# The last two expert slots gathered half by half, fillers on TensorE, and the expert sum in two banks

**Trace summary.** One profiled execution on the slowest core, in us unless ns is written; L12 is line 12 of the kernel. 1 busy time (PEld: TensorE's weight loads), 2 busy tenths in 40 slices (PEclk: granted clock), 3 DMA queues, 4 the chain that ended last, 5 costly groups with the idle time before them and its releaser, 6 DMA issues.

```text
span 396.4 us, 4463 instructions; the slowest of 8 cores (394.2 to 396.4 us)
## 1 busy us (share of the span) xinstructions
PE 252.1 (64%) x1691; PEld 133.0 (34%) x1691; DVE 220.7 (56%) x544; ACT 71.1 (18%) x178; POOL 99.4 (25%) x88
## 2 busy tenths in 40 slices
PE   2879698498899760796041763655636565666774
PEld 1666387355578760685010100100101000101501
DVE  0325447934641638194499748945489454444453
ACT  2313033222321020023122101200012000000102
POOL 0000001960010000026130742274422544443000
PEclk9989789889999895699555755565555656555855
DMA  7999999999999999999999999999999999999980
GB/s 192 314 335 320 339 334 324 335 341 332 348 330 334 338 316 314 337 332 335 349 326 343 335 340 327 342 320 341 340 335 339 328 341 327 330 332 338 326 283 34
DMA packets 18745, 127.08 MB, mean 321 GB/s; under 512 B 2338, under 2 KB 2850, under 8 KB 4260
## 3 DMA queue, kind: packets, MB, share of 16 engines
q0 software_dynamic: 9360, 67.11, 50.0%
q1 hardware_dynamic: 8784, 59.25, 45.3%
q10 hardware_dynamic: 580, 0.44, 0.4%
HBM read 126.53 MB, written 0.26 MB: 320 GB/s over the span
## 4 chain that ended last, share of the span: by engine, by line
DMA 49%; PE 25%; DVE 15%; issue 4%; SPq 3%; ACT 2%; POOL 1%; DVEq 0%; POOLq 0%
DMA ring<-in_experts,idx 32%; DMA ring<-in_ada_mix 9%; DMA ring<-in_ada_rows 8%; PE ps L1060 7%; PE ps L1240 5%; SPq L417 2%; PE ps L962 2%; PE ps L1008 2%; DVE ring L681 2%; DVE ring L911 1%; PE ps L1138 1%; PE ps L1107 1%; POOL ring L477 1%; PE ps L1151 1%; PE ps L1143 1%
## 5 line engine op out<-in xcount | busy, mean ns | idle before, releaser
L1240 PE MATMUL ps<-ring,diag 128*64 128x512 f32 x256 | 108.5, 965 | 92.2 <-DVE diag L919 91.9
L477 POOL DMA_INDIRECT ring<-in_experts,idx x63 | 74.4, 1181 | 166.5 <-PE ps L1240 89.9
L911 DVE SCALAR_TENSOR_TENSOR ring<-ring,hf_tok 128x1024 f32<-128x1024 f32 x64 | 78.7, 1231 | 66.1 <-DMA ring<-in_experts,idx 66.0
L1240 PEld LDWEIGHTS ps<-ring,diag 128*64 128x64 f32 x256 | 19.2, 188 | 178.2 <-DVE diag L919 173.7
L681 DVE SCALAR_TENSOR_TENSOR ring<-ring,silu_row 128x1024 f32<-128x1024 f32 x32 | 37.7, 1220 | 16.6 <-DMA ring<-in_ada_rows 16.6
L628 ACT ACTIVATE gel<-dot 128x1 f32<-128x1 f32 x64 | 13.0, 203 | 154.6 <-DVE ring L911 154.6
L1060 PE MATMUL ps<-ring,hfd 128*64 128x128 f32 x256 | 17.0, 298 | 8.0 <-DVE hfd L846 8.0
L919 DVE TENSOR_SCALAR diag<-fold,gel,gate 128x64 f32<-128x64 f32 x64 | 19.9, 310 | 1.4 <-ACT gel L628 1.4
L1008 PE MATMUL ps<-w_kva,x_t 128*128 128x192 f32 x96 | 19.6, 359 | 1.4 <-DVE w_kva L700 1.3
L1008 PEld LDWEIGHTS ps<-w_kva,x_t 128*128 128x128 f32 x96 | 17.6, 211 | 3.8 <-issue 1.9
L1060 PEld LDWEIGHTS ps<-ring,hfd 128*64 128x64 f32 x256 | 16.0, 152 | 8.5 <-issue 8.3
(11 more groups left out here) (213 smaller groups left out, 311.8 us busy)
## 6 DMA issues: line engine op xcount, KB each, us to landing
ring<-in_ada_rows SPq DMA_DIRECT2D x16, 1024.0 KB, 29.0
ring<-in_ada_mix SPq DMA_DIRECT2D x8, 1024.0 KB, 24.4
ring<-in_w_gate SPq DMA_DIRECT2D x8, 1024.0 KB, 28.3
ring<-in_wq SPq DMA_DIRECT2D x8, 1024.0 KB, 26.1
ring<-in_w_poolx SPq DMA_DIRECT2D x4, 1024.0 KB, 22.8
ring<-in_w_out SPq DMA_DIRECT2D x4, 1024.0 KB, 17.6
x_t<-in_x_t SPq DMA_DIRECT2D x4, 768.0 KB, 20.1
ring<-in_uq SPq DMA_DIRECT2D x2, 768.0 KB, 34.1
```

What stands on the lines that cost most here:

```text
L477: g.indirect_dma_start(out=ring[at % RING][:, :], out_offset=None, in_=a["experts"], in_offset=bass.IndirectOffsetOnAxis(ap=idx[:, s:s + 1 ...
L911: v.scalar_tensor_tensor(out=u, in0=u, scalar=1.0, in1=hf_tok[:, :], op0=ALU.mult, op1=ALU.mult, accum_out=dot[:, s:s + 1]).then_inc(dot_r ...
L1240: ins = mm(ps[half * OWN:(half + 1) * OWN, 2, :], diag[s % 4][:, :], rows[:, half * D // 2:(half + 1) * D // 2], start=(s == 0), stop=(s = ...
```

**Timings so far.**

- median of 3 runs: 398.18 us (397.37 to 398.24)
- the profiled execution: 398.12 us
- its span on the slowest core (core 0): 396.4 us; the other cores 394.2 to 396.3 us
- busy, core 0: TensorE 64%, VectorE 56%, GpSimd 25%, ScalarE 18%
- DMA, core 0: 127.08 MB, mean 321 GB/s
- gathers of expert rows: 50.0% of the time of 16 DMA engines, 26.9 us from issue to landing (median)

**Computes.**

```python
q = (xc @ peer_wq).reshape(n_tok, PEER_HEADS, 2, PEER_HALF)
s = jnp.einsum('thpc,pnc->thpn', q, peer_keys)          # 2 x 128 scores a head
s_top, i_top = lax.top_k(s, PEER_TOPK)                  # 16 of each
...                                                     # 16 best of the 256 sums: experts
g = jax.nn.softmax(best, axis=-1)
u = peer_u[experts]                                     # 8 heads x 16 rows of 1024
v = peer_v[experts]
a = jax.nn.gelu(jnp.einsum('thkd,td->thk', u, xc), approximate=False) * g
return jnp.einsum('thk,thkd->td', a, v)                 # the expert sum
...
x_new = x_mid + gt_f * rmsnorm(peer_ffn(...), g_ffn_post)
```

**Modification.** The program gets four edits.

- The last two slots, 62 and 63, are gathered in halves: u of 62, u of 63, v of 62, v of 63. Four half gathers take the place of one whole and two half ones. All four are issued when the buffer of slot 52 is free, which only slot 63 waited for before. TensorE waits for the v half of each of the two slots. VectorE makes four index vectors instead of two.
- Behind the matmuls of slots 55 to 59 TensorE runs four, behind those of 60 and 61 three 128x128 matmuls (`ones` with `ident`) into bank 7, which nothing reads.
- A slot's two matmuls of 512 columns become four of 256 columns, first both halves' left part into bank 2 (`side` 0), then both halves' right part into bank 3 (`side` 1). In slot 63 a semaphore (`acc_left`) tells when side 0 is complete.
- ScalarE squares side 0 when `acc_left` comes, and side 1 at the end; VectorE multiplies each side with the gain; TensorE folds the two sums with two matmuls that add up in bank 6.

```diff
+LAST = 2
+WARM = {s: 4 for s in range(SLOTS - 9, SLOTS - 4)} | {SLOTS - 4: 3, SLOTS - 3: 3}
...
-        o_ss = sb("o_ss", [P, 1])
+        o_ss = sb("o_ss", [P, 2])
...
                 wait_free(pool, at)
-                if s == SLOTS - 1:
-                    break
+                if s >= SLOTS - LAST:
+                    continue
                 g.indirect_dma_start(out=ring[at % RING][:, :], out_offset=None, in_=a["experts"],
...
-            pool.wait_ge(idx_last_ready, 2)
-            for n, rows_of in enumerate((rows_in[s % RING], v_last_in)):
-                g.indirect_dma_start(out=ring[at % RING][:, n * D:(n + 1) * D], out_offset=None, in_=halves,
-                                     in_offset=bass.IndirectOffsetOnAxis(ap=idx_last[n][:, :], axis=0),
-                                     ).then_inc(rows_of, 16)
+            pool.wait_ge(idx_last_ready, 2 * LAST)
+            for l in range(LAST):
+                s = SLOTS - LAST + l
+                g.indirect_dma_start(out=ring[(NCH + s) % RING][:, 0:D], out_offset=None, in_=halves,
+                                     in_offset=bass.IndirectOffsetOnAxis(ap=idx_last[l][0][:, :], axis=0),
+                                     ).then_inc(rows_in[s % RING], 16)
+            for l in range(LAST):
+                s = SLOTS - LAST + l
+                g.indirect_dma_start(out=ring[(NCH + s) % RING][:, D:2 * D], out_offset=None, in_=halves,
+                                     in_offset=bass.IndirectOffsetOnAxis(ap=idx_last[l][1][:, :], axis=0),
+                                     ).then_inc(v_last_in[l], 16)
...
             f(spare[:, 2:3], col("eps"), ACT.Sqrt)
-            act.wait_ge(v_used, SLOTS)
-            f(y_sq.rearrange("p k t -> p (k t)"), bank(2), ACT.Square, accum_out=o_ss[:, :]).then_inc(o_sq_ready, 1)
+            for side, done, n in ((0, acc_left, 1), (1, v_used, SLOTS)):
+                act.wait_ge(done, n)
+                w = slice(side * D // 4, (side + 1) * D // 4)
+                f(y_sq.rearrange("p k t -> p (k t)")[:, w], bank(2 + side, D // 4), ACT.Square,
+                  accum_out=o_ss[:, side:side + 1]).then_inc(o_sq_ready, 1)
             act.wait_ge(o_sum_done, 1)
...
-                        for n in range(2):
-                            v.tensor_scalar(idx_last[n][:, :], idx[:, SLOTS - 1:], 2.0, float(n), ALU.mult,
-                                            ALU.add).then_inc(idx_last_ready, 1)
+                        for l in range(LAST):
+                            of = SLOTS - LAST + l
+                            for n in range(2):
+                                v.tensor_scalar(idx_last[l][n][:, :], idx[:, of:of + 1], 2.0, float(n), ALU.mult,
+                                                ALU.add).then_inc(idx_last_ready, 1)
...
-            dve.wait_ge(o_sq_ready, 1)
-            step.add(v.tensor_tensor(gcol_row[:, :], bank(2), gcol_row[:, :], ALU.mult))
+            for side in range(2):
+                dve.wait_ge(o_sq_ready, side + 1)
+                w = slice(side * D // 4, (side + 1) * D // 4)
+                step.add(v.tensor_tensor(gcol_row[:, w], bank(2 + side, D // 4), gcol_row[:, w], ALU.mult))
...
-                if s == SLOTS - 1:
-                    pe.wait_ge(v_last_in, 16)
+                if s >= SLOTS - LAST:
+                    pe.wait_ge(v_last_in[s - SLOTS + LAST], 16)
                 rows = ring[(NCH + s) % RING][:, D:2 * D]
-                for half in range(2):
-                    ins = mm(ps[half * OWN:(half + 1) * OWN, 2, :], diag[s % 4][:, :], rows[:, half * D // 2:(half + 1) * D // 2],
-                             start=(s == 0), stop=(s == SLOTS - 1), tile_position=(0, half * OWN))
+                for side in range(2):
+                    for half in range(2):
+                        at = half * D // 2 + side * D // 4
+                        ins = mm(ps[half * OWN:(half + 1) * OWN, 2 + side, 0:D // 4], diag[s % 4][:, :], rows[:, at:at + D // 4],
+                                 start=(s == 0), stop=(s == SLOTS - 1), tile_position=(0, half * OWN))
+                    if s == SLOTS - 1 and side == 0:
+                        ins.then_inc(acc_left, 1)
                 ins.then_inc(v_used, 1)
+                for _ in range(WARM.get(s, 0)):
+                    mm(bank(7, P), ones[:, :], ident[:, :], start=True, stop=True)
...
-            mm(bank(3, 1), fold[:, :], o_ss[:, :], start=True, stop=True).then_inc(o_sum_done, 1)
+            mm(bank(6, 1), fold[:, :], o_ss[:, 0:1], start=True, stop=False)
+            pe.wait_ge(o_sq_ready, 2)
+            mm(bank(6, 1), fold[:, :], o_ss[:, 1:2], start=False, stop=True).then_inc(o_sum_done, 1)
```

More of the change, by code:

```diff
@@ L292, in build @@
         x_mid_tok = y_tok
-        idx_last = [sb(f"idx_last{n}", [P, 1], U32) for n in range(2)]
+        idx_last = [[sb(f"idx_last{s}_{n}", [P, 1], U32) for n in range(2)] for s in range(LAST)]
         gcol_row = sb("gcol_row", [P, D // 2])
@@ L378, in build @@
         logits_ready, gate_exp, idx_ready = sem("logits_ready"), sem("gate_exp"), sem("idx_ready")
-        idx_last_ready, v_last_in = sem("idx_last_ready"), sem("v_last_in")
+        idx_last_ready = sem("idx_last_ready")
+        v_last_in = [sem(f"v_last_in{n}") for n in range(LAST)]
         dot_ready, gelu_ready, diag_ready = sem("dot_ready"), sem("gelu_ready"), sem("diag_ready")
+        acc_left = sem("acc_left")
         o_sq_ready, o_sum_done, o_std_ready, out_ready, out_stored = map(
@@ L634, in _ @@
             f(spare[:, 2:3], col("eps"), ACT.Sqrt)
-            act.wait_ge(v_used, SLOTS)
-            f(y_sq.rearrange("p k t -> p (k t)"), bank(2), ACT.Square, accum_out=o_ss[:, :]).then_inc(o_sq_ready, 1)
+            for side, done, n in ((0, acc_left, 1), (1, v_used, SLOTS)):
[3 more added lines that the diff above has]
+                  accum_out=o_ss[:, side:side + 1]).then_inc(o_sq_ready, 1)
             act.wait_ge(o_sum_done, 1)
-            f(o_std[:, :], bank(3, 1), ACT.Sqrt, scale=1.0 / D, bias=col("eps")).then_inc(o_std_ready, 1)
+            f(o_std[:, :], bank(6, 1), ACT.Sqrt, scale=1.0 / D, bias=col("eps")).then_inc(o_std_ready, 1)
         @block.vector
```

**After the run.** Change in run time: -0.38%.

The changed kernel takes 396.76 us (median; before, beside it, 398.21). The ratio is 0.9962, with a 95% interval of 0.9947 to 0.9977: 1.5 us faster, 0.9 to 2.1 by the interval. 396.5 had been forecast. The profiled execution took 396.31 us against 398.12.

What follows compares the result with a forecast made beforehand. Bound by the last gather and TensorE's last two slots behind it, at half clock. Slowest core 5 loses 1.55 us, to 394.75, which is 1.65 below 396.4; so 398.12 becomes 396.5, range 395.4 to 397.9.

Steps and rivals of the forecast that it cites:

- Order of the gathers and dots: On core 0, dot 62 starts at 384.35 behind `diag` 61; slot 63's matmuls may start at 387.94, 1.24 us earlier.
- The last v: The v half of slot 63 lands at 388.0 on core 0 and at 388.5 on core 5.
- the last v lands later than now against slot 61's rows: Sign that the prediction is wrong: slot 63's v half lands later, relative to slot 61's rows, than before the change.
- Matmuls in four pieces: On TensorE, 256-column pieces cost no more than 512-column ones; extra cost taken as nothing on all 64 slots.
- Fillers: Behind slots 55 to 61: 0.24 us each at full clock, costing nothing while TensorE waits; clock full until slot 63.
- Squares and split: On core 0 ScalarE is free at 389.04, two squares end at 389.96, 1.92 us less; the split gives nothing back.
- The sum: Span falls 1.9 us to 394.5 on core 0, 1.55 to 394.75 on core 5, the slowest; time 396.5.

Runs made afterwards that it cites:

- the run with twelve: The whole change with 12 fillers behind each of slots 55 to 61, instead of four or three; ratio 1.0262 of the kernel before.
- the run without the root: The whole change with the root of the expert half's norm replaced by a square, so no table load behind the last GELU; ratio 0.9966 of before.
- eight gathers more: The whole change with slots 54 to 61 also gathered as u then v halves; ratio 1.0016 of the kernel before.

**Why the prediction was right.**

The tails of the kernels, us:

| | gathers as before | halves |
|---|---|---|
| neither | 8.41, again 8.18 | 7.70 |
| split | not run | 7.42 |
| fillers | 7.55 | 6.61 |
| fillers and split | 7.52 | 6.34, again 6.37 |

*Order of the gathers and dots: right.* On core 0 dot 62 starts straight behind `diag` 61 and dot 63 1.73 later, as worked out; on cores whose u half came later (1, 2 and 7) the dot waits for it. Slot 62 is released by a DMA; on cores 3 and 4 the fillers of slot 61 end only 0.1 ahead of it.

*The last v: too early.* I had it within 0.06 of `diag` 63 on core 0. There slot 63 starts at 386.62, 0.70 behind the end of its `diag` at 385.92. Against the rows of slot 61 this v landed 5.86 us later on core 0; 5.47 had been worked out, and before it was 5.55. Over the cores whose landings the trace tells, it is 5.80 against 5.51, so the prediction's sign "the last v lands later than now against slot 61's rows" did show, by 0.3; but the two runs with fillers and the gathers as before have 5.67 and 5.70, so only part of it can be the extra gather. Data decides the start of slot 63 on six cores, `diag` on two (3 and 4), and the run with three slots in halves shows that faster dots add nothing.

*Matmuls in four pieces: right within a slot.* 1.08 us per slot at the full level either way, four of 512 columns or eight of 256, and 1.97 at half. Whether they cost nothing over all 64 slots, as was assumed, is open (below).

*Fillers: right in price and effect.* 0.24 each, from the run with twelve. Without them the clock was at half in the last slots of most cores in the runs of the halves alone and of halves with split; with them and the gathers of the change it was full on every core, except late on two cores of one run. The rule of the Trainium skill weighed in the prediction ("TensorE: Matmul & The Clock Gate", "Why this matters for your kernels"), that short gaps keep the clock, would have made them worthless; the run of the halves alone speaks against it: on core 7 the clock fell behind gaps of 1.70 and 2.01 us, neither of them long by that rule. They are worth 0.9 of tail without the halves and 1.1 with them.

*Squares and split: the term that was mis-sized.* I had ScalarE free just as TensorE ends and the split giving nothing back (0.18 lost). That is so on core 4. On core 0 the late v puts TensorE's end at 387.70, ScalarE is free at 387.09, and the first square starts at 387.31, ahead of TensorE's end. So the split is worth 0.27 of tail with the other two parts, where -0.18 had been worked out, and 0.03 without the halves.

*The sum.* 1.55 to 1.92 less was worked out for the span, 2.07 and 2.04 (against the first profile of before; 1.81 against the second) is what the tail lost. Both misses shorten the tail: less is left to do behind a v that lands later, and the split hides most of one square. In the time a later v costs. The time came out 0.3 us from the forecast because a tail shorter than worked out and a loss ahead of it nearly cancelled; that part is luck.

*What stays open.* The times moved by 1.5 and 1.1 us, 0.5 to 0.9 less than the tails. With fillers and split the gap is 1.1 us, with halves and split 0.9, beyond the intervals of these two runs. What is missing must lie ahead of the last landing. The time is that of the core whose rows come last, which is another one from execution to execution; the mean of the spans of all eight cores, over the executions behind the ratios, is steadier. Here it stands against that of the kernel before on the same chip (standard errors 0.07 to 0.13), us:

| | mean span | tail |
|---|---|---|
| halves | -0.43 | -0.71 |
| fillers | -0.83 | -0.86 |
| halves and fillers | -1.66 | -1.80 |
| halves and split | -0.27 | -0.99 |
| fillers and split | -0.33 | -0.89 |
| whole change, again | -1.61 | -2.04 |
| before, again | -0.07 | -0.23 |

Without the split the spans lose nearly what the tails lose (0.0 to 0.3 short); with it they fall 0.4 to 0.7 short. Pair by pair (halves, fillers, both; the last two across chips), the split shortens the tail by 0.03 to 0.28 and leaves the mean span 0.05 to 0.50 longer, so some 0.3 to 0.5 us seem to go ahead of the last landing, and on balance it wins nothing. That would fit a cost of the eight shorter passes and the doubled weight loads in each of the 64 slots, which the prediction put at nothing, but no run has the split alone and no trace shows where such a cost would arise. From slot 52 to the last landing the means over the cores of single executions go from 33.14 to 33.89 us among kernels that move the same bytes, and before itself has 33.34 and 33.81.

**What to carry to other kernels.**

Where the last rows of a stream set the end, look at what each consumer reads of a row: ordering the transfers by who needs them first moved the wait from a chain of three engines to the last bytes alone on six of eight cores. Work that only keeps TensorE's clock is worth placing in stages whose rows show TensorE waiting, and it must fit between two arrivals. Two parts that each shorten a chain may show in the time of the slowest core only together (here 0.3 us each with an interval across zero, 1.8 together), so measure the cell with both, look at the mean over the cores beside the slowest one, and measure the unchanged kernel as well before explaining half a microsecond.

**What the runs showed of the hardware.**

- The length of the last gap alone does not tell whether the clock stays full: in the run without the root two cores fell to half inside slot 63 after 1.63 us without work ahead of slot 62, while core 7 of the changed kernel kept it after 1.68; with gaps of 1.67 to 2.67 us (eight gathers more) three of eight cores kept it; with fillers and split core 7 lost it ahead of slot 63 after gaps of 1.32 and 0.64.
- Splitting a gather of 8 KB rows in two cost 0.06 to 0.17 us with the DMA share at 0.99 up to 10 us ahead of the last packet.
- A filler of 128x128 with 128 columns took 0.24 us at the full level, and 24 passes in a row ran without a gap (2.88 us).
